# Transposed attention loaded in parts inside the state-space chunk loop; carried states transposed one chunk later

### What is the reference?

```python
att = attn_fn(q, k, v, qi, wi, ki).reshape(B, T, ATT_WIDTH) * silu(ga)
...
states = einsum('bclhn,bhcl,bclhp->bchpn', Bh, decay_states, X)
states = concatenate([h0[:, None], states], axis=1)   # h0: carried state, 8 x 8 x 64 x 128 for the sample
...
y = (y_diag + y_off).reshape(Bsz, nc * q, SSM_HEADS, SSM_HEAD_DIM)[:, :T]
...
out = concatenate([att, ssm], axis=-1) @ w_out
y_out = x + rmsnorm(out, g_post)
```

### What was edited?

Three things change. The wait for the loads of `H0N` moves from before chunk 1 (that is, before `chunk_a(2)`) to behind `chunk_b(1)`. Columns 128 to 511 of `attT` are loaded inside the chunk loop once chunk 3 is transposed, and columns 512 to 1023 once chunk 7 is, each from the queue that also issues the loads of `zt`. Only columns 0 to 127, the first row group, are still loaded after the sample's state-space product (`s_sample_y`).

```diff
-        s_att_in = [sem(f"s_att_in{n}") for n in range(2)]
+        s_att_in = [sem(f"s_att_in{n}") for n in range(3)]
...
                 for n in range(2, NT):
                     sp.wait_ge(s_y_gated, n - 1)
                     sp.dma_start(zt[n % 2], zs[n * P:(n + 1) * P, :]).then_inc(s_z_in[n % 2], 16)
+                    if n == 4:
+                        for par in range(2):
+                            sp.wait_ge(s_att_stored[par], 64)
+                        sp.wait_ge(s_chunk_T, 4)
+                        sp.dma_start(attT[:, :, P:4 * P], atts[:, :, P:4 * P]).then_inc(s_att_in[1], 16)
+                    if n == 7:
+                        sp.wait_ge(s_chunk_T, 8)
+                        sp.dma_start(attT[:, :, 4 * P:SEQ], atts[:, :, 4 * P:SEQ]).then_inc(s_att_in[2], 16)
...
                 sp.wait_ge(s_sample_y, 1)
-                for half in range(2):
-                    sp.dma_start(attT[:, :, 512 * half:512 * half + 512], atts[:, :, 512 * half:512 * half + 512]).then_inc(s_att_in[half], 16)
+                sp.dma_start(attT[:, :, 0:P], atts[:, :, 0:P]).then_inc(s_att_in[0], 16)
...
                     chunk_b(n)
                     if n == 0:
                         probs_back()
-                        pe.wait_ge(s_h0_in, 16 * BD)
                     else:
+                        if n == 1:
+                            pe.wait_ge(s_h0_in, 16 * BD)
                         carried_state(n - 1)
                         if n == 1:
                             pe.wait_ge(s_back_out, 5)
...
-                        pe.wait_ge(s_att_in[t // 4], 16)
+                        pe.wait_ge(s_att_in[(t + 2) // 3 if t < 4 else 2], 16)
```

### What does the profiler show before the change?

The page is one execution under the profiler, slowest core; times in us unless marked ns, Lnnn a source line. Parts: engine busy times, 40 slices in busy tenths (PEclk is TensorE's granted clock), DMA queues, the critical chain, the costliest instruction groups (busy, mean ns, idle before and its releaser), DMA issues. The chain is left out here.

```text
span 1184.5 us, 13609 instructions
## 1 busy us (share of the span) xinstructions
PE 1013.0 (86%) x4655; PEld 540.2 (46%) x4655; DVE 787.1 (66%) x1609; ACT 463.8 (39%) x783; POOL 267.6 (23%) x271
## 2 busy tenths in 40 slices
PE   1899757899999998979999856778886899799997
PEld 0677324444444444345445433445564443454442
DVE  1512695589888989976996347998975674633322
ACT  4112663346665666035553245456652110300000
POOL 0000000000000000022443226987741787000000
PEclk9999898999999999989999975799997999779999
DMA  8200303101303122133010484665549566542211
GB/s 276 78 4 5 143 5 142 72 27 45 110 35 109 41 103 69 40 125 108 37 46 27 98 278 126 194 179 145 147 129 305 160 182 198 177 147 72 71 40 40
DMA packets 66693, 128.40 MB, mean 108 GB/s; under 512 B 10357, under 2 KB 27181, under 8 KB 66117
## 3 DMA queue, kind: packets, MB, share of 16 engines
q1 hardware_dynamic: 55108, 85.31, 21.5%
q0 software_dynamic: 11520, 42.29, 12.1%
HBM read 103.23 MB, written 24.35 MB: 108 GB/s over the span
## 5 line engine op out<-in xcount | busy, mean ns | idle before, releaser
L763 PE MATMUL ps<-WA,hT 128*128 128x512 f32 x512 | 222.5, 597 | 0.2 <-ACTq L927 0.2
L1163 DVE TENSOR_SCALAR_CACHE_REDUCE R<-scores,bracket 128x384 f16<-128x384 f32 (+2 forms) x192 | 169.0, 942 | 1.1
L763 PEld LDWEIGHTS ps<-WA,hT 128*128 128x128 f32 x512 | 97.5, 191 | 122.5 <-issue 122.2
L591 POOL TENSOR_TENSOR WK<-WK,pt 128x512 f16<-128x512 f16 x32 | 46.2, 1455 | 388.1 <-DVE WK L1207 388.1
L945 ACT ACTIVATE XB<-XB,bracket 32x4100 f16<-32x4100 f32 x32 | 118.6, 3707 | 0.0
L814 PE MATMUL ps<-hT,WA 128*128 128x512 f32 x256 | 113.9, 600 | 0.0
L1485 POOL DMA_INDIRECT hT<-in_cache_v,row_index x64 | 69.9, 1092 | 27.1 <-issue 12.8
L1485 POOL DMA_INDIRECT hT<-in_cache_k,row_index x64 | 70.0, 1093 | 20.4 <-POOLq L1271 9.5
L814 PEld LDWEIGHTS ps<-hT,WA 128*128 128x128 f32 x256 | 48.1, 193 | 57.8 <-issue 57.6
L2217 DVE TENSOR_SCALAR rope_sb<-rope_sb 128x1 f32<-128x1 f32 (+2 forms) x11 | 1.7, 153 | 96.0 <-ACT R L1961 94.6
L654 PE MATMUL ps<-WA,hT 128*128 128x296 f32 x256 | 65.0, 413 | 0.4 <-ACT hT L864 0.4
(11 more groups left out here) (379 smaller groups left out, 1711.6 us busy)
## 6 DMA issues: line engine op xcount, KB each, us to landing
WA<-in_w_in SPq DMA_DIRECT2D x7, 2048.0 KB, 8.8
XB<-in_x_prompt SPq DMA_DIRECT2D x16, 512.0 KB, 8.1
out_proj<-QIT SPq DMA_DIRECT2D x32, 256.0 KB, 2.0
QIT<-out_proj SPq DMA_DIRECT2D x32, 256.0 KB, 4.1
XB<-out_proj SPq DMA_DIRECT2D x6, 1024.0 KB, 9.7
xbc_t<-R SPq DMA_DIRECT2D x8, 528.0 KB, 2.8
out_y_prompt<-R SPq DMA_DIRECT2D x8, 512.0 KB, 2.9
XB<-xbc_t SPq DMA_DIRECT2D x1, 2560.0 KB, 12.1
```

Of the source, the lines that this page charges most:

```text
L591: nc.gpsimd.tensor_tensor(OBV[par][:, 1, :, :].rearrange("p c (b t) -> p c b t", t=TD), OB[par].rearrange("p c (b t) -> p c b t", t=TD), p ...
L763: ins = pe.matmul(ps[0:m, t % 3, :], hT[:, k, t * P:t * P + m], W[:, buf, k, :], start=(k == 0), stop=(k == KT - 1))
L1163: V.tensor_scalar(junk[:, offs[n]:offs[n] + L], SC[:, offs[n]:offs[n] + L], mid[:, k:k + 1], None, ALU.is_ge, ALU.add, accum_out=cnt[:, k: ...
```

### What were the times without the change?

| what | value |
| --- | --- |
| time, median of 3 runs | 1184.43 us (1180.74 to 1189.01) |
| time of the profiled execution; its span | 1186.28 us; 1184.5 us |
| PE, DVE, ACT, POOL busy | 1013.0, 787.1, 463.8, 267.6 us |
| granted TensorE clock, mean | 0.937 of full |
| gathers of values (L1485, 64 of them): GpSimd time of one, median; issue to landing, min/median/max of keys and values | 948 ns; 3.3/3.9/8.1 us |
| loads of `H0N` (L1433, 8 of them): issued; issue to landing, max | 892.5 to 904.6; 11.4 us |

### What happened to the run time?

The edit saved 0.69% of the run time.

The changed kernel takes 1176.22 us (median of 13 runs) against 1183.1 us for the kernel before: a ratio of 0.9931, 95% interval 0.9918 to 0.9945, which is 8.2 us (6.5 to 9.7) faster.

The account below looks back on a forecast made before the run. The prediction took the kernel to be bound by waits through the carried states' loads, then GpSimd's gathers and their landings, then the output projection. A capped gain of 9.0 us less 3 given back made 6 us: 1178.4 us, range 1173 to 1184.

Parts of the forecast that it names:

- 6.8 us of idle time: Ahead of chunk 2's transposes: TensorE, idle 7.74 us for the carried states, can start about 6.8 us earlier.
- 2.5 us of clock: Chunk 2's pass, 8.93 us after the idle stretch against 6.39 for the next: the clock stays up, another 2.5 us.
- the cap: At the first carried state: the carried states land only at about 910.1 us, so at most 9.0 us is gained.
- carried through the loop: In the chunk loop: first values and all following gathers move as much, GpSimd having idled until they freed a buffer.
- its landing 11 us ahead of need: At the output projection: attT was in place some 11 us before it, so moving its loads gains nothing there.
- what was given back: Among the loop's gathers: delay beside attT (a third of its loads' about 8 us) and w_out, estimated at 3 us.
- The strongest way to the other side: Loads delay the last gathers by full length at both places, about 16 us against 9 gained: 1191 us.

### Why was the prediction right?

**The main cause is the moved wait.** Before the change TensorE stood 7.7 us ahead of chunk 2, waiting for the sample's carried states, which chunk 2 does not need. With that wait behind chunk 2's pass, and nothing else changed, the kernel took 1174.1 us for 1183.9, 9.7 us faster (7.0 to 12.3). The whole change gave 8.2 us (6.5 to 9.7).

**The gain had the two parts that were forecast.** 6.8 us of idle time and 2.5 us of clock were named, capped by the landing of the carried states at 9.0 us. Counted from the first chunk's transposes, the first carried state came at 21.9 us for 30.9: 9.0 us earlier. Idle time went from 7.7 to 1.0 us; the pass took 6.7 us for 8.9, at a granted clock of 1.00 for 0.70; and the carried states landed 0.15 us after TensorE was ready, so the cap did bind. (With the wait moved alone it did not: in that profile chunk 1's pass ran slowly, the first carried state came at 22.7 us, and TensorE waited for no landing there.) That idle time costs twice was shown apart: with 6.3 us of useless matmuls in the old gap, the pass started at the same landing and took 6.4 us for 8.9, and the kernel was 4.5 us faster (2.8 to 6.3), more than the pass alone explains; 9.7 us of them outlasted the gap, and nothing was gained (ratio 0.9997, 0.9979 to 1.0015). The size forecast for it came from a single profile and is not fixed: with the early loads of attT alone, the wait in its old place, the pass behind 9.4 us of idle time took 7.8 us and not 8.9. The Trainium skill tells of both directions: "TensorE: Matmul & The Clock Gate", section "Part 1: The HAM clock gate", has an idle TensorE fall to 1.2 GHz and a busy one come back to 2.4; this trace agrees, with a mean clock of 0.70 over the 8.9 us behind the gap and 1.00 over the 6.7 us behind almost none.

**The gain was carried through the loop,** as argued: GpSimd's gathers wait for TensorE to free a buffer, so they moved with the first values: GpSimd's first gather behind its long wait for TensorE began at 912.2 us for 922.0. With the wait moved alone the whole kernel was 9.7 us faster (7.0 to 12.3), so nothing of the 9.0 us was seen to be lost on the way.

**Moving attT gained nothing at the projection,** as argued from its landing 11 us ahead of need. The early loads alone left the time where it was: 1184.4 for 1183.9 us, ratio 1.0001 (0.9983 to 1.0019).

**The term that was mis-sized is what was given back:** 3 us were forecast for the delay that attT and `w_out` would bring to the gathers, which is why 6 us in all were expected and 8.2 came. The 3 us were a rough estimate, a third of the loads' 8 us and a little more; no row gave that share. The mechanism is in the traces: on the chains through the loop, gathers that travelled beside attT landed after 5.2 to 8.4 us where most others took about 3.8 and none over 5.1, and TensorE's waits for gathers were 9.4 us on average in four profiles with the early loads, 7.5 in four without. The price in time is too small to be resolved: the early loads alone cost 0.1 us (-2.0 to 2.2), the kernel with both changes gained 8.2 us (6.5 to 9.7) where the wait moved alone gained 9.7 (7.0 to 12.3), a difference within the noise, and making the loads twice left the changed kernel's time as it was (1175.3 us, with a ratio to the kernel before of 0.9934 for 0.9931). The strongest way to the other side, that the loads delay the gathers by their full length, thus did not occur. "DMA: Bandwidth & Descriptors" of the Trainium skill, section "SWDGE vs HWDGE vs iDMA", says that each DMA engine takes in turn the queues of GpSimd's transfers and those of SyncE's; longer landings beside a plain load agree with that, but no run here tells in what share. `w_out` cost nothing that could be seen, and could hardly have: in the kernel after it had landed at about 914.3 us, 2 us after the first of these gathers began.

**A first reading of the traces did not hold up against their scatter.** The first profile after the change showed the loop (from the first carried state to the sample's transposes behind it) 3.0 us longer than before, just the forecast amount. A second profile of the same kernel showed it 3.1 us shorter than the first. One profile of each kernel can't settle 3 us of this loop.

**Left open.** The stretch behind the loop was 1.0 us shorter in both profiles after the change, and nearly so with the moved wait alone (38.2 us for 39.0), but not with the early loads alone (39.0) or with the moved wait and the loads made twice (39.2), so it follows neither change. And with useless matmuls in the old gap, 7 or 11 of them, the sample's state products (32 records) took 8.4 us for 9.7 in the kernel before, at a clock of 0.83 for 0.72, though what precedes them is the same work. This may be why the 7 gave more than the 2.5 us of its pass; no run isolated it. Chunk 1's pass, which has some 3 us of idle time ahead of it in every profile, took from 6.3 us (granted clock 1.00) to 9.3 us (0.67). That scatter changes how long TensorE then waits for the carried states, and it was not looked into.

### What carries over to other kernels?

Ask of every wait whether the very next work needs what it waits for; a wait that fits behind one more piece of ready work saves the idle time, and often again a part of the slow stretch that follows idle time on TensorE (1.4 to 2.5 us here), until the landing itself becomes the limit. A load that already lands ahead of need gains nothing by going earlier, and before a delay of a few microseconds in a loop paced by gathers is put down to traffic, the loop should be profiled twice.

### What did the runs show of the hardware?

- Useless matmuls made a kernel faster: 6.28 us of them in a gap of about 8.5 us kept the granted clock at 1.00, even with 2.17 us idle behind them, while 7.74 us of plain idle time had left 0.70 over the next pass, and 9.39 us in another profile 0.81.
- A float32 matmul of 128x512 is two records here: seven took 6.28 us in a row and eleven 9.71, so 0.88 to 0.90 us each, although each record is shown with 592 ns.
- The same idle time does not always cost the same: with about 3 us of it ahead of chunk 1's pass (2.9 to 3.2 us), the pass ran at a mean granted clock of 1.00 in two of eight profiles, 0.79 in five and 0.67 in one, for 6.3, 8.0 and 9.3 us.
- Single landings of gathers went from about 3.8 to as much as 8.44 us beside a plain load of 1024 KB; of that the loop showed about 2 us on average, within its scatter.
